# Requesting the value weights of a retention head ahead of its first key tiles

## The edit

In each pass of stage B, SyncE executes the request of the value chunk (two halves of 512 KB, each behind its wait in `load_half`) before the three key loads of the first batch, where it stood behind them. Nothing else differs.

```diff
             def stage_b(r, last):
+                retention_chunk(r * B_CH + (C0_B + 1), r, 1)
                 keys(r * 2)
-                retention_chunk(r * B_CH + (C0_B + 1), r, 1)
                 values(r * 2)
```

## What the kernel has to compute

```python
h = x @ w_in
qa, ka, va, za, qr, kr, vr, zr, ga, gb = jnp.split(h, SPLIT_POINTS, axis=-1)
o_a = dilated_mixture_attention(qa, ext_k, ext_v, lens)      # ext_k, ext_v: cache rows, then the new ones
qr = rotary(qr, pos); kr = rotary(kr, pos) * (R_KEY_DIM ** -0.5)
o_r, s_new = retention_chunkwise(qr, kr, vr, s0)             # vr = x @ (its 256 columns of w_in per head)
...
y_a = (silu(za) * o_a) @ w_pa
y_b = (silu(zr) * o_r) @ w_pb
out = (sigmoid(ga) * y_a + sigmoid(gb) * y_b) @ w_o
y = layer_norm(ALPHA * x + out)
```

## Baseline

| | before |
|---|---|
| median of three runs | 1137.92 us (1135.24 to 1138.06) |
| the profiled execution | 1139.09 us, span 1137.4 us |
| mean granted clock of TensorE | 0.966 |
| busy: TensorE, VectorE, ScalarE, GpSimd | 91%, 51%, 32%, 12% |
| chain that ended last: TensorE, VectorE, issue, DMA | 78%, 9%, 5%, 4% |
| of it, DMA of `cslot` from the 2048 cache | 3% |

### Profiler output for the unedited kernel

One profiled execution on the slowest core, in us unless ns is written; L12 is line 12 of the kernel. 1 busy time (PEld: TensorE's weight loads), 2 busy tenths in 40 slices (PEclk: granted clock), 3 DMA queues, 4 the chain that ended last, 5 costly groups with the idle time before them and its releaser, 6 DMA issues.

```text
span 1137.4 us, 21837 instructions
## 1 busy us (share of the span) xinstructions
PE 1032.7 (91%) x7844; PEld 933.9 (82%) x7844; DVE 585.1 (51%) x1142; ACT 365.2 (32%) x524; POOL 138.5 (12%) x144
## 2 busy tenths in 40 slices
PE   5999999999999969887988898879887999999892
PEld 4999999999999969574957496749674999999892
DVE  4346335334434635766576656665766523332338
ACT  4133224313413513233323332433244533343100
POOL 0101011010101101303030303030303000000003
PEclk8999999999999989998999899989999999999997
DMA  8767675575767544337343633454343886878512
GB/s 266 249 229 249 221 245 205 201 231 181 252 221 245 179 157 155 124 126 234 126 151 125 222 133 129 152 199 156 120 161 96 289 292 232 296 260 277 195 38 83
DMA packets 136925, 219.00 MB, mean 193 GB/s; under 512 B 7744, under 2 KB 102592, under 8 KB 135168
## 3 DMA queue, kind: packets, MB, share of 16 engines
q1 hardware_dynamic: 132320, 205.38, 53.3%
q0 software_dynamic: 3920, 10.89, 2.9%
q10 hardware_dynamic: 656, 2.36, 0.6%
HBM read 206.01 MB, written 99.88 MB: 269 GB/s over the span
## 4 chain that ended last, share of the span: by engine, by line
PE 78%; DVE 9%; issue 5%; DMA 4%; ACT 2%; POOL 1%; SPq 0%; DVEq 0%; POOLq 0%; ACTq 0%
PE bank L642 18%; PE bank L644 17%; PE bank L643 17%; PE bank L637 7%; PE bank L868 4%; PE bank L672 3%; DMA cslot<-in_cache_kv_w_dram 3%; DVE part_l L1432 2%; PE bank L729 2%; PE bank L751 2%; PE bank L904 1%; PE bank L1005 1%; DVE qm L1446 1%; ACT part_h L1167 1%; PE bank L884 1%
## 5 line engine op out<-in xcount | busy, mean ns | idle before, releaser
L642 PE MATMUL bank<-wh,xh 128*128 128x256 f32 x640 | 190.0, 297 | 15.1 <-DVE vr L1518 8.3
L642 PE MATMUL bank<-xh,wh 128*128 128x288 f32 x640 | 193.0, 302 | 2.0 <-POOL wl L618 2.0
L644 PE MATMUL bank<-xh,wl 128*128 128x288 f32 x640 | 189.2, 296 | 0.0
L643 PE MATMUL bank<-xl,wh 128*128 128x288 f32 x640 | 189.2, 296 | 0.0
L643 PE MATMUL bank<-wl,xh 128*128 128x256 f32 x640 | 184.9, 289 | 0.0
L644 PE MATMUL bank<-wh,xl 128*128 128x256 f32 x640 | 184.7, 289 | 0.0
L642 PEld LDWEIGHTS bank<-wh,xh 128*128 128x128 f32 x640 | 127.0, 198 | 18.1 <-DVE vr L1518 9.1
L643 PEld LDWEIGHTS bank<-wl,xh 128*128 128x128 f32 x640 | 127.0, 198 | 0.6
L1071 ACT ACTIVATE wh<-raw 128x1024 fp32r<-128x1024 f32 (+1 forms) x104 | 101.3, 1016 | 78.8 <-PE bank L672 70.6
L644 PEld LDWEIGHTS bank<-wh,xl 128*128 128x128 f32 x640 | 126.6, 198 | 0.0
L1240 DVE TENSOR_TENSOR wl<-raw,wh 128x1024 fp32r<-128x1024 f32 (+1 forms) x96 | 109.2, 1176 | 33.6 <-ACT wh L1071 23.9
(11 more groups left out here) (202 smaller groups left out, 1887.4 us busy)
## 6 DMA issues: line engine op xcount, KB each, us to landing
cslot<-in_cache_kv_w_dram SPq DMA_DIRECT2D x48, 1024.0 KB, 5.9
out_dram<-in_cache_kv_w_dram SPq DMA_DIRECT2D x20, 2040.0 KB, 10.3
raw<-in_w_in_dram SPq DMA_DIRECT2D x128, 256.0 KB
out_dram<-in_cache_kv_w_dram SPq DMA_DIRECT2D x24, 1020.0 KB, 9.3
out_dram<-in_cache_kv_w_dram SPq DMA_DIRECT2D x20, 504.0 KB, 5.2
raw<-in_w_in_dram SPq DMA_DIRECT2D x16, 512.0 KB
out_dram<-in_cache_kv_w_dram SPq DMA_DIRECT2D x24, 252.0 KB, 3.4
out_dram<-kv POOLq DMA_DIRECT2D x16, 256.0 KB, 3.2
```

The lines of the kernel that those rows point to most:

```text
L642: pe.matmul(out, lhs[0](k), rhs[0](k), start=(k == 0), stop=False)
L643: pe.matmul(out, lhs[0](k), rhs[1](k), start=False, stop=False)
L644: last = pe.matmul(out, lhs[1](k), rhs[0](k), start=False, stop=(k == n - 1))
```

## On the chip

Slower: a run takes 2.8% more time than it did.

| | before | after |
|---|---|---|
| median of four runs | 1137.36 us (1135.24 to 1138.06) | 1169.54 us (1167.75 to 1169.69) |
| ratio | | 1.0278, 95% interval 1.0265 to 1.0291 |
| profiled execution, its span | 1139.09 us, 1137.4 us | 1167.75 us, 1166.1 us |
| mean granted clock of TensorE | 0.966 | 0.958 |

The account below looks back on a forecast made before the run. The landing of the first key tiles was taken to bound each pass's start; 25.5 us over three passes plus 3 us in the first make 28.5 us, giving 1166 us, range 1157 to 1174.

Parts of the forecast that it names:

- What sets the start of a pass: Start of a retention pass: the landing of the first key tiles sets its end; TensorE has no other work.
- When the keys go out: SyncE, second pass: stands at the second half's wait until 534.0 us, then requests the keys at about 535.5.
- How long they travel: First key tiles, issue to landing: 7 us with half a chunk of weights ahead, landing near 542.5, not 534.0.
- The sum: Later first-key landing at the start of three passes: 8.5 us each, 25.5 us.
- The first pass: Weights' buffer free, keys only behind 1 MB of weights: 1.1 us issue and about 2.5 us transfer make 3 us.
- That nothing gives the time back: Later in a pass: nothing waits on a fixed clock that could swallow the loss; the chain goes through TensorE and evictions.
- The way to the other side: Not-slower case: GpSimd splits earlier, delayed keys land in 3 us, about 1138 us; chance within 0.3% 0.04, faster 0.02.

## Looking back

### Why the prediction was right

The prediction was 1166 us, in a range of 1157 to 1174 us; 1169.54 us was measured. The main cause of the 32 us is a wait that the change puts in front of the first key loads of passes two to four: SyncE issues in program order, and the request of the value weights has to wait until GpSimd has split the query/key weights out of the same buffer. With that wait alone in front of the keys, and the weights' request left where it was, the kernel took 1161.14 us, 23.5 us more than the 1137.6 us of the kernel before.

- **What sets the start of a pass.** The prediction said that the landing of the first key tiles does, and that no other work of TensorE can fill the gap. TensorE's wait for key tiles grew from 14.4 to 44.7 us while its busy time stayed at 1032 us. When only the first key slot was asked for ahead of the wait and the other two behind it, the kernel took 1137.36 us, the time of before. So it is the first slot whose landing counts, and none of the others.
- **When the keys go out.** It said that SyncE stands until the second half is split and issues the keys 1.5 us later. Measured in the second pass: split ended at 535.4 us, larger key transfer issued at 536.89, 1.5 us later. A shorter wait agrees: with only half of the value chunk ahead, SyncE waits for one of the two splits (2.3 us) less in each of these passes, and the kernel took 1161.27 us, 8.3 us less than with the whole chunk.
- **How long they travel.** The prediction took 7 us from issue to landing, with half a chunk of weights ahead; the three passes showed 7.08, 6.64 and 8.21 us. With the wait but no weights ahead the same transfers took 6.04, 6.49 and 6.58 us. The Trainium skill, "Perfetto Trace Analysis", section "Per-instruction lifecycle: what the profiler-reported window actually captures", says that the reported window of a DMA instruction leaves out the movement of its data; the trace agrees, as the issue of the larger key transfer shows 0.57 us in SyncE's queue and its landing came 7.08 us after its start.
- **The sum.** 8.5 us for each of three passes: 8.5, 9.0 and 9.4 us were measured. This is the term that was a little small, 25.5 us against 26.9 us; it was worked out at the second pass and carried over to the two others, where the keys had landed sooner before (7.5 and 7.6 us after issue, in place of 9.0 us), so that there was more to lose.
- **The first pass.** It was put at 3 us; the changed order in that pass alone cost 2.4 us (ratio 1.0021, 1.0010 to 1.0032). The size fits, its working does not: 1.1 us of issue and 2.5 us of transfer are 3.6 us, and 6.4 us for 1.28 MB would make 5 us for the 1 MB of weights, not 2.5 us. In the changed kernel the larger key transfer went out 2.0 us after SyncE's first request in place of 0.5 us, so issue cost 1.5 us, and it landed 7.3 us after its issue in place of 6.4 us, so the weights cost 0.9 us. That 3 us came so near to 2.4 us is in part luck.
- **That nothing gives the time back.** It holds. From the last pass's first transpose to the end it is 373.5 us before and 373.8 us after.
- **The way to the other side.** The prediction named an earlier split, since the query/key weights no longer share the DMA engines with the keys. It did not come: in the second pass the split began 7.7 us after the request of these weights in both kernels (521.64 to 529.37 and 523.08 to 530.80 us). What sets it is ScalarE's work and not the transfer: ScalarE began its own half of the split straight behind its copy of a score row, with no idle time between, and that copy had waited 4.2 us for TensorE (rows below). The second half of this way, keys alone on the engines landing in 3 us, fails too: the quickest first key transfer of a pass took 6.0 us, with the wait and no weights ahead.

ScalarE at the second pass, in the kernel before:

```profile
527.76 0.59 ACT L1177 ACTIVATE srow<-bank 32x512 f32<-32x512 f32 x1 [4.21 <-PE bank L909]
528.25 2.24 ACT L1071 ACTIVATE wh<-raw 128x1024 fp32r<-128x1024 f32 x2
```

What the runs do not split further: the wait alone (23.5 us) and the first pass (2.4 us) make 26 us. The rest of about 6 us falls in passes two to four, where the keys are issued 0.6 us later than with the wait alone (in the second pass 13.8 against 13.2 us after the request of the query/key chunk) and land 1.0, 0.2 and 1.6 us later after their issue. From the request of the query/key chunk to the landing these are 4.6 us in the profiled executions, of which 3.6 us are left in the steps from one first transpose to the next (1.7, 0.1 and 1.8 us). The other 2 to 3 us of the difference between the medians were not located; the profiled execution of the changed kernel is 1.8 us below the median of its four.

### What to carry to other kernels

Before a request is moved up in an in-order queue, read what it waits for and not only what it brings: here the weights were not needed for a long time, and their wait for a shared buffer held back the transfer that the next stage stood still for. Ask the trace when that wait ends and whether the requests now behind it have slack; the loss per pass is the later issue, less what the transfer gains by travelling beside fewer others (in the second pass 10.5 us less 2.0 us, as the landing came 7.1 us after the issue in place of 9.0 us), and it can be summed before the run. If the early request is wanted, put only the first-needed piece ahead of the wait: the first key slot ahead and the other two behind cost nothing (ratio 0.9999, 0.9990 to 1.0008).

The Trainium skill, "DMA: Bandwidth & Descriptors", section "Issuing engines are not separate DMA queues", says that requests from several engines run on the same 16 DMA engines and that spreading them saves only the time in which the sequencer starts the transfer, usually small beside the transfer itself. The rows agree on that time: SyncE's issue of the larger key transfer shows 0.57 us, its landing came 6 to 9 us later. A wait that stands ahead of a request in the same queue is another thing and was not small, 23.5 us over three passes. No run here issued the value weights from another engine, so whether that takes the wait out of the keys' way remains untried.

### What the runs showed of the hardware

A longer idle time of TensorE did not cost more of its clock. The granted clock in the stretch from the first transposes of the second pass to those of key tile 2, which holds the same work, is in the view of stretches, limited to TensorE: the stretch and its us, busy time of the matmuls and their number, granted clock, DMA share, GB/s. In the kernel before, after 3.0 us idle:

```profile
534.10:540.10 6.00, 5.97 (x34) 0.64 1.02 357
```

In the changed kernel, after 11.55 us idle:

```profile
544.10:549.30 5.20, 5.19 (x34) 0.74 0.76 287
```

In the kernel that asks for the first key slot ahead of the wait and for the other two behind it, after 1.1 us idle:

```profile
531.80:538.60 6.80, 6.80 (x34) 0.56 0.77 261
```

Here the shortest idle time had the lowest mean clock. Over all four passes idle time and clock do not go together: before, 7.5, 3.0, 1.5 and 2.5 us of idle time were followed by 6.0, 5.9, 6.6 and 5.5 us for this work; in the changed kernel, 9.9, 11.6, 10.9 and 12.3 us by 6.0, 5.2, 6.4 and 5.6 us. The matmuls of the stretch show two paces, 0.21 us apart at first and 0.12 us later, which go with the lower and the higher of the clock's two levels (1.2 and 2.4 GHz). In the changed kernel the clock stood at 0.50 through the last 7.7 us of the idle time. In the second pass the faster pace began 4.3 us after the first transpose before, 2.8 us in the changed kernel, and about 6 us with the first key slot ahead of the wait. Where in time the clock rises moved the same work of this pass between 5.2 and 6.8 us, which is why 1.9 us of an earlier start left only 1.0 us at the next tile. Why it rises at one moment and not at another, these runs do not show.
